# A mixture-of-experts tail by scaled, adding scatters onto residual rows in DRAM

### Which function is being tuned?

```python
def hierarchical_moe(h, ...):        # top-1 group of 4, top-2 of its 4 experts
    g_w, g_idx = lax.top_k(softmax(h @ w_gr + b_gr), 1)
    e_val, e_idx = lax.top_k(e_logits_of_that_group, 2)
    e_w = softmax(e_val) * g_w       # weight of each of a token's two experts
    for g in range(N_GROUPS):        # 16 experts, D = 1024, D_EXPERT = 256
        act = silu(h @ w_gate) * (h @ w_up) * combine   # combine: e_w or 0
        y = y + act @ w_down
    return y

x = x + mixer_sublayer_output
x = x + hierarchical_moe(rms_norm(x, ln2_g), ...)
return rms_norm(x, final_norm_g)
```

### What does the change do?

Each slot now has a row index (its token, or a spare row 512 + p for an unused slot) and a routing weight. The weight is brought into slot order by three more groups of one-hot matmuls, since it is cut into three bfloat16 parts, and multiplies the rows when they leave PSUM. The residual rows are stored into a new DRAM buffer of 640 rows; each expert's rows are scattered there with addition, every scatter after the one before has ended. The tail loads the sums into x_rows; its additions, and the scaling of two tiles by ScalarE and GpSimd, are gone.

```diff
@@ -166,9 +166,11 @@
         gsm = sb("gsm", [P, 4, TILES])
         group_exp = sb("group_exp", [P, TILES, GROUPS])
         taken = sb("taken", [P, COLS])
-        slot_to = sb("slot_to", [P, COLS + SETS], I32)
         slot_of = sb("slot_of", [P, COLS + SETS], I32)
         gather_at, scatter_at = sb("gather_at", [P, SETS], I32), sb("scatter_at", [P, SETS], I32)
+        spare_row = sb("spare_row", [P, 1])
+        weight_part, weight_rest = sb("weight_part", [P, 3, TOPK, TILES], BF16), sb("weight_rest", [P, TOPK, TILES])
+        slot_weight = sb("slot_weight", [P, COLS])
         dve_tick, pool_tick = sb("dve_tick", [1, UNITS]), sb("pool_tick", [1, 2 * SETS])
         fullest = sb("fullest", [1, 4])
         turns_i = sb("turns_i", [1, 2], I32)
@@ -217,14 +219,15 @@
         slot_hot = part(front, TOPK * TILES * P // 2).bitcast(BF16).rearrange("p (n s) -> p n s", n=TOPK * TILES)
         place_hot, place_low, place_high = (part(front, TOPK * TILES * COLS // 2).bitcast(BF16)
                                             .rearrange("p (n s) -> p n s", n=TOPK * TILES) for _ in range(3))
-        y_pairs = [set0[:, 0:2 * D], set0[:, 2 * D:4 * D], set1[:, 0:2 * D], set1[:, 2 * D:4 * D]]
+        place_weight = [part(front, TOPK * TILES * COLS // 2).bitcast(BF16)
+                        .rearrange("p (n s) -> p n s", n=TOPK * TILES) for _ in range(3)]
         bank = [ctx.enter_context(nc.psum_tensor(f"bank{i}", [P, 512], F32)) for i in range(8)]
         S, T, O_BANK, PQ, PK, PV = bank[0:2], bank[2:4], bank[4], bank[5], bank[6], bank[7]
         h2_dram = nc.dram_tensor("h2_dram", [SEQ, D], F32).ap()
-        y_dram = nc.dram_tensor("y_dram", [SEQ * TOPK, D], F32).ap()
+        sum_dram = nc.dram_tensor("sum_dram", [SEQ + P, D], F32).ap()
         x_in, gain_in, small_in = [sem(f"x_in{t}") for t in range(TILES)], sem("gain_in"), sem("small_in")
...
@@ -339,6 +343,9 @@
             for t in range(TILES):
                 sp.wait_ge(h2_ready, t + 1)
                 sp.dma_start(h2_dram[t * P:(t + 1) * P, :], h2_rows[:, t, :]).then_inc(h2_stored, 16)
+            for t in range(TILES):
+                sp.dma_start(sum_dram[t * P:(t + 1) * P, :], x_rows[:, t, :]).then_inc(x1_stored, 16)
+            sp.dma_start(sum_dram[SEQ:, :], x_rows[:, 0, :]).then_inc(x1_stored, 16)
             sp.wait_ge(h2_ready, TILES)
             sp.dma_start(gain_row[:, :], gain_final.partition_broadcast(P)).then_inc(gain_in, 16)
             sp.wait_ge(turns_ready, 1)
@@ -357,13 +364,13 @@
             for b in range(SETS):
                 sp.wait_ge(scattered[b], turns * 16)
             for t in range(TILES):
-                sp.dma_start(y_pairs[t], y_dram[t * P * TOPK:(t + 1) * P * TOPK, :]
-                             .rearrange("(p k) d -> p (k d)", k=TOPK)).then_inc(y_in[t], 16)
+                sp.dma_start(x_rows[:, t, :], sum_dram[t * P:(t + 1) * P, :]).then_inc(y_in[t], 16)
             for t in range(TILES):
                 sp.wait_ge(out_ready[t], 1)
                 sp.dma_start(out[t * P:(t + 1) * P, :], h2_rows[:, t, :]).then_inc(stored, 16)
             sp.wait_ge(stored, 16 * TILES)
             sp.wait_ge(h2_stored, 16 * TILES)
+            sp.wait_ge(x1_stored, 16 * (TILES + 1))
         @block.gpsimd
@@ -385,16 +392,18 @@
             own.mark(pool.memset(ones[:, :], 1.0))
             own.mark(pool.memset(neg_ones[:, :], -1.0))
             own.wait()
-            pool.memset(slot_to[:, COLS:], 2 * BIG).then_inc(consts_ready, 1)
+            pool.memset(slot_of[:, COLS:], BIG).then_inc(consts_ready, 1)
             pool.iota(dist_i, pattern=[[-1, SEQ]], base=SEQ - P, channel_multiplier=1).then_inc(iota_ready, 1)
             pool.iota(neg_dist, pattern=[[1, SEQ]], base=P - SEQ, channel_multiplier=-1,
                       allow_small_or_imprecise_dtypes=True).then_inc(iota_ready, 1)
             pool.iota(iota[:, :], pattern=[[1, P]], base=0, channel_multiplier=0,
                       allow_small_or_imprecise_dtypes=True).then_inc(iota_ready, 1)
-            pool.iota(token_low[:, :, :], pattern=[[1, TOPK], [0, TILES]], base=1, channel_multiplier=TOPK,
+            pool.iota(spare_row[:, :], pattern=[[1, 1]], base=SEQ + 1, channel_multiplier=1,
                       allow_small_or_imprecise_dtypes=True).then_inc(iota_ready, 1)
-            pool.iota(token_high[:, :, :], pattern=[[0, TOPK], [TOPK * P, TILES]], base=0, channel_multiplier=0,
+            pool.iota(token_low[:, :, :], pattern=[[0, TOPK], [0, TILES]], base=1, channel_multiplier=1,
+                      allow_small_or_imprecise_dtypes=True).then_inc(iota_ready, 1)
+            pool.iota(token_high[:, :, :], pattern=[[0, TOPK], [P, TILES]], base=0, channel_multiplier=0,
                       allow_small_or_imprecise_dtypes=True).then_inc(iota_ready, 1)
             for h, s in enumerate(SLOPES):
                 pool.memset(slope[:, h:h + 1], s).then_inc(iota_ready, 1)
@@ -419,7 +428,7 @@
             pool.wait_ge(h2_stored, 16 * TILES)
             pool.wait_ge(turns_ready, 1)
             turns = pool.value_load(turns_i[0:1, 0:1], min_val=EXPERT_TURNS, max_val=EXPERT_TURNS * SLOT_TURNS)
-            last_token, last_row = pool.to_reg(SEQ - 1), pool.to_reg(SEQ * TOPK - 1)
+            last_token, last_row = pool.to_reg(SEQ - 1), pool.to_reg(SEQ + P - 1)
             pool.wait_ge(slots_ready, 1)
             def gather(it, b):
@@ -438,27 +447,28 @@
                 pool.wait_ge(y0_copied, it * SETS + b + 1)
                 pool.wait_ge(y1_copied, it * SETS + b + 1)
-                own.step(pool.tensor_copy(scatter_at[:, b:b + 1], slot_to[:, bass.ds(it * SETS + b, 1)]))
+                own.step(pool.tensor_copy(scatter_at[:, b:b + 1], slot_of[:, bass.ds(it * SETS + b, 1)]))
+                if b:
+                    pool.wait_ge(scattered[b - 1], it * 16 + 16)
+                else:
+                    pool.wait_ge(scattered[SETS - 1], it * 16)
                 pool.tensor_tensor(pool_tick[:, SETS + b:SETS + b + 1], ones[0:1, 0:1], ones[0:1, 0:1], ALU.add)
-                pool.indirect_dma_start(out=y_dram, out_offset=bass.IndirectOffsetOnAxis(ap=scatter_at[:, b:b + 1].bitcast(U32), axis=0),
+                pool.indirect_dma_start(out=sum_dram, out_offset=bass.IndirectOffsetOnAxis(ap=scatter_at[:, b:b + 1].bitcast(U32), axis=0),
                                         in_=y_slot[:, b, :], in_offset=None,
-                                        bounds_check=last_row, oob_is_err=False).then_inc(scattered[b], 16)
+                                        bounds_check=last_row, compute_op=ALU.add).then_inc(scattered[b], 16)
             for b in range(SETS):
+                if b == SETS - 1:
+                    pool.wait_ge(weights_done, 1)
                 gather(0, b)
+            pool.wait_ge(x1_stored, 16 * (TILES + 1))
             with pool.Fori(0, turns) as it:
                 own.enter(it, 2 * SETS)
                 for b in range(SETS):
                     pool.wait_ge(xT_done, it * SETS + b + 1)
                     gather(it + 1, b)
                     scatter(it, b)
-
-
-            pool.wait_ge(gain_in, 48)
-            for t in range(2):
-                pool.wait_ge(scaled, t + 1)
-                pool.tensor_tensor(h2_rows[:, t, :], h2_rows[:, t, :], gain_row[:, :], ALU.mult).then_inc(out_ready[t], 1)
         @block.tensor
@@ -702,6 +712,13 @@
                     mm = pe.matmul(bank[5][:, 0:COLS], slot_hot[:, n, :], place[:, n, :],
                                    start=(n == 0 and place is place_low), stop=(n == TOPK * TILES - 1 and place is place_high))
             mm.then_inc(slots_done, 1)
+
+            for i in range(3):
+                pe.wait_ge(weights_placed, i + 1)
+                for n in range(TOPK * TILES):
+                    mm = pe.matmul(bank[6][:, 0:COLS], slot_hot[:, n, :], place_weight[i][:, n, :],
+                                   start=(n + i == 0), stop=(n == TOPK * TILES - 1 and i == 2))
+            mm.then_inc(weights_done, 1)
             XT, GU, AT, Y = bank[0:2], bank[2:4], bank[4], bank[5:7]
@@ -752,6 +769,8 @@
                     for half in range(2):
                         if c == 0 and not (isinstance(it, int) and it * SETS + b == 0):
                             pe.wait_ge((y0_copied, y1_copied)[half], it * SETS + b)
+                        elif c == 0 and half:
+                            pe.wait_ge(weights_ready, 1)
                         cols = slice(half * 512, (half + 1) * 512)
                         pe.matmul(Y[half][:, :], actT_high[:, b % 2, c, :], down_high[:, c, cols], start=(c == 0), stop=False,
                                   skip_group_check=True)
@@ -993,7 +1012,7 @@
                 act.wait_ge(y_done, it * (2 * SETS) + 2 * b + 1)
                 if not isinstance(it, int):
                     act.wait_ge(scattered[b], it * 16)
-                act.activation(y_slot[:, b, 0:512], bank[5][:, :], ACT.Copy).then_inc(y0_copied, 1)
```

(88 more changed lines are left out.)

### What does the profiler show before the change?

How to read it: one execution, slowest core, us unless ns; L and a number is a source line. 1 busy time by engine, 2 the same in 40 slices (tenths; PEclk the granted TensorE clock), 3 DMA queues, 4 the chain that set the end, 5 groups by cost and what they waited for, 6 DMA issues and landing times.

```text
span 557.0 us, 6840 instructions
## 1 busy us (share of the span) xinstructions
PE 476.8 (86%) x2134; PEld 337.3 (61%) x2134; DVE 319.6 (57%) x689; ACT 270.5 (49%) x526; POOL 104.0 (19%) x154
## 2 busy tenths in 40 slices
PE   1599999999999999998999992499999999999300
PEld 1477777767777778563554582277777777776200
DVE  3946466563747332244123537388697796996176
ACT  4534464535545663434100331287676875975132
POOL 2010000000000000000000000405555474473312
PEclk9699999999999997999999975599999999999755
DMA  7249321222212110050014082359989899820173
GB/s 264 88 144 423 144 75 38 75 64 86 76 38 75 39 38 1 0 203 24 1 28 200 0 304 111 118 186 377 362 330 395 336 388 372 319 85 18 39 297 151
DMA packets 16436, 87.88 MB, mean 158 GB/s; under 512 B 4514, under 2 KB 4642, under 8 KB 11682
## 3 DMA queue, kind: packets, MB, share of 16 engines
q1 hardware_dynamic: 11234, 79.26, 37.3%
q0 software_dynamic: 5184, 8.40, 4.2%
HBM read 85.55 MB, written 12.58 MB: 176 GB/s over the span
## 4 chain that ended last, share of the span: by engine, by line
PE 75%; DVE 11%; issue 5%; ACT 4%; DMA 3%; POOLq 0%; SPq 0%; DVEq 0%; ACTq 0%; POOL 0%
PE bank L485 25%; PE bank L617 8%; PE bank L729 4%; PE bank L735 3%; PE bank L734 3%; PE bank L736 3%; PE bank L510 3%; PE bank L587 3%; PE bank L756 3%; PE bank L521 3%; PE bank L758 3%; PE bank L760 3%; PE bank L542 2%; PE bank L714 2%; DVE x_rows L1395 2%
## 5 line engine op out<-in xcount | busy, mean ns | idle before, releaser
L617 PE MATMUL bank<-mixer_w,o_all 128*128 128x512 f32 x128 | 56.6, 596 | 1.8 <-DVE x_rows L1183 1.8
L485 PE MATMUL bank<-hT_high,w_qv_high 128*128 128x512 f32 x128 | 53.1, 415 | 1.7 <-DVE hT_low L1093 1.6
L485 PE MATMUL bank<-hT_high,w_qv_low 128*128 128x512 f32 x128 | 50.9, 398 | 0.0
L485 PE MATMUL bank<-hT_low,w_qv_high 128*128 128x512 f32 x128 | 50.9, 398 | 0.0
L853 ACT ACTIVATE attn<-attn,neg_max 128x128 f32<-128x128 f32 (+3 forms) x48 | 26.7, 558 | 48.6 <-DVE neg_max L1124 48.5
L1332 DVE TENSOR_TENSOR set_low<-set,gu_high 128x1024 fp32r<-128x1024 f32 x36 | 42.9, 1217 | 3.3 <-ACT gu_high L969 2.8
L617 PEld LDWEIGHTS bank<-mixer_w,o_all 128*128 128x128 f32 x128 | 23.9, 190 | 31.4 <-issue 28.4
L1077 DVE TENSOR_TENSOR w_qv_low<-w_raw,w_qv_high 128x1024 fp32r<-128x1024 f32 x16 | 19.6, 1223 | 39.1 <-ACT w_qv_high L809 39.1
L969 ACT ACTIVATE gu_high<-set 128x1024 fp32r<-128x1024 f32 x36 | 37.0, 1060 | 9.5 <-issue 7.3
L1183 DVE SCALAR_TENSOR_TENSOR x_rows<-bank,mix_root,x_rows 128x512 f32<-128x512 f32 x24 | 17.6, 748 | 37.2 <-PE bank L617 37.2
L734 PE MATMUL bank<-gu_high,xT_high 128*128 128x512 f32 x96 | 38.9, 405 | 0.0
(11 more groups left out here) (217 smaller groups left out, 1075.7 us busy)
## 6 DMA issues: line engine op xcount, KB each, us to landing
set<-w_expert SPq DMA_DIRECT2D x12, 2048.0 KB, 10.0
w_raw<-w_qkv SPq DMA_DIRECT2D x24, 512.0 KB, 3.5
set<-w_expert SPq DMA_DIRECT2D x12, 1024.0 KB, 11.9
attn<-w_expert SPq DMA_DIRECT2D x4, 2048.0 KB, 10.4
mixer_w<-w_out SPq DMA_DIRECT2D x1, 4096.0 KB, 14.0
attn<-w_expert SPq DMA_DIRECT2D x4, 1024.0 KB, 6.1
set<-y_dram SPq DMA_DIRECT2D x4, 1024.0 KB, 7.8
x_rows<-x SPq DMA_DIRECT2D x4, 512.0 KB, 6.6
```

Source lines behind the costliest of these rows:

```text
L485: mm = pe.matmul(dst[:, :], w_split[w][of_w][:, c, :], hT[of_h][:, c, :], start=(c + k == 0), stop=(c == KC - 1 and k == 2))
L617: mm = pe.matmul(bank[MIX_BANKS[m]][:, :], o_all[:, n, t * P:(t + 1) * P], wo[:, n, half * 512:(half + 1) * 512], start=(n == lo), stop=(n ...
```

### How fast was the old version?

| what | value |
|---|---|
| time, median of 3 runs (lowest to highest) | 558.86 (558.72 to 559.43) |
| the profiled execution: its own time, its span | 558.74, 557.0 |
| TensorE busy in the span | 476.8 (86%) |
| VectorE, ScalarE, GpSimd busy | 319.6, 270.5, 104.0 |
| chain that ended last, share of the span | TensorE 75%, VectorE 11%, ScalarE 4%, DMA 3% |
| gate and up weights of set 3 asked for in the loop, at | 392.82, 432.19, 471.60: 39.4 for 4 experts, 9.85 for one |
| software DMA queue (gathers and scatters) | 8.40 MB of 87.88 MB |

### What happened to the run time?

The edit cost 0.89% of the run time.

| | median us | lowest to highest | ratio to before, 95% interval |
|---|---|---|---|
| before, same chips | 558.79 | 557.85 to 559.43 | |
| changed kernel | 562.89 | 562.81 to 565.52 | 1.0089 (1.006 to 1.0118) |

The change makes the kernel 0.9% slower. The execution profiled took 565.52 us, with a span of 563.8 us; three others took 562.8 to 562.9 and a fourth, which is not in the median, 564.3, so single microseconds of this trace are not typical, its shape is.

A forecast was written before the change was run, and what follows sets the result against it. TensorE was taken to set the expert loop's pace, with the tail behind the last expert hidden by nothing. 558.9 - 11 (tail) + 3.5 (adding scatter) + 1 (loop traffic) is 552.4; predicted 552 us, range 546 to 561.

The forecast's parts named there:

- The tail: Behind the last expert: half the bytes, no weighted additions; 18.3 us from first load instead of 29.4, 11 us gained.
- The last scatter: Ahead of the tail loads: an adding scatter lands in 6 to 7 us, not 3.3; loads start 3 to 4 later.
- The start: Before the first expert: weight parts, 24 small matmuls and a copy, mostly within TensorE's wait for the first gather; under 0.5 us.
- The loop: In the expert loop: extra traffic on engines 0.92 busy, weights asked for almost three experts ahead; nothing to about 1 us.
- The rival named in the forecast: In the expert loop: adding scatters exceed one expert's 9.85 us, late gathers stop TensorE; about 567 us; chance of slower 0.19.

### Why was the prediction wrong?

The forecast was 552 us in a range of 546 to 561; measured were 562.89 against 558.79 before.

*The tail.* The forecast was 18.3 us from the first load to the end instead of 29.4, since half the bytes are loaded and nothing is added. The trace shows 17.7, so the tail gave 11.7 us. This step held: with plain scatters and no wait between them the kernel took 547.99 us, and with the additions, no wait and gathers issued two experts earlier 550.61.

*The last scatter.* An adding scatter was forecast to land 6 to 7 us after issue instead of 3.3, with the loads 3 to 4 us later. They start 6.05 us after it instead of 3.34, so 2.7 us later. The landing held; the delay was a little less than forecast.

*The start.* Three more groups of one-hot matmuls and a copy were to cost under 0.5 us ahead of the first expert. The first expert matmul starts at 358.19 instead of 357.90, but the first expert's result leaves PSUM at 377.66 instead of 376.14. In between TensorE's granted clock stayed longer at the lower level: 0.50 in 360 to 362 us and 0.57 in 362 to 364, against 0.80 and 1.00 in the kernel before. So this step was off too, with 1.5 us in place of 0.5; in the six variants run later, which have the same start, it was 0.5 to 1.7 us.

*The loop.* Here the step failed that expected "nothing to about 1 us" from the extra traffic, since weights are asked for almost three experts ahead. The weights indeed never made TensorE wait. But the last scatter went out at 540.03 us instead of 524.29, 15.7 us later, more than the 11.7 us that the tail gave; 14.2 us of it came after the first scatter. The sum of the forecast counted the new wait between scatters once, behind the last one, and not in the loop. The main cause of the slower kernel is that adding scatters, each waiting for the one before, take longer under the stream of weights than an expert does: between 425 and 489 us they went out 12.8 us apart, against 9.85 us for an expert. It works on two paths at once. On the first, GpSimd stands in that wait (60.9 us between 350 and 530 us) with the next gathers behind it, which then take long to land themselves (the one before the longest stop of TensorE 14 us); TensorE waited 12.2 us for gathered rows, and in the loop of the kernel before not at all. On the second, the chain of sixteen scatters is itself so long that the tail can start only at 546 us.

Either path alone keeps the time up. With the wait removed alone (a buffer for each weight set) the kernel took 560.82 us; with the gathers issued two experts earlier alone 565.28; with both 550.61. Of the two ingredients, taking away the additions alone gave 554.34, and taking away additions and wait 547.99; so each of the two spoils the loop without the other. Without the wait the additions still cost 12.8 us (560.82 against 547.99), without the additions the wait costs 6.4 (554.34 against 547.99), and together they cost 14.9, all by the medians. 2.6 us of the additions' share is the longer landing of the last scatter. The spare rows are not in it: with them dropped the kernel took 564.72, and plain scatters of all 128 rows without the wait gave 547.99. Nor is it the share of the DMA engines' time: gathers and scatters took 24.1% of it between 366 and 486 us instead of 12.2%, but 16.9% with the spare rows dropped, and that kernel was no faster.

A stop costs more than its length. TensorE idled for 6.47 us ahead of 469.90; after that the eight transposes that follow took 1.97 us together (1.04 in undisturbed steps), and the granted clock was 0.51 in 466 to 470 us and 0.63 in 470 to 474, against 1.00 in both stretches of the kernel before; 1.00 is the level of 2.4 GHz and 0.50 that of 1.2 GHz. The Trainium skill, "TensorE: Matmul & The Clock Gate", section "HAM oscillation — how this bites in real kernels", describes such a fall after waits for a DMA; the trace agrees. The last expert's result left PSUM 15.6 us later than before: 1.5 us from the start, 12.2 of waits for gathered rows, and 1.9 that are left, with the slower matmuls at the lower clock among them.

What misled: the landing time of a scatter was read from the idle end of the trace, 3.3 us. Between 366 and 486 us the same trace had 10.6 us (median) for a plain scatter, already more than the 9.85 of an expert. As long as no instruction waited for it, that cost nothing; the change made each of them a link of a chain. The rival named in the forecast was this mechanism: adding scatters slower than an expert, gathers held back behind them, 567 us. The forecast left 0.19 for any slower result, although the number for it stood in the trace.

The wait cannot simply be left out. The Trainium skill, "DMA: Bandwidth & Descriptors", section "Rules for kernel authors", says that an accumulating DMA reads its destination and writes it later, and that another write in between is lost, so that one has to wait for the earlier one's semaphore. No run here shows a lost sum; the runs without the wait gave each weight set its own buffer, and a kernel that used the result would have to add four buffers in the tail, which was not tried.

Left open: what of an adding scatter's time is the reading of the destination and what is the order of packets in the queue. That dropping a third of the queue's bytes changed nothing says only that it is neither the bytes nor the share of the engines. The runs without the wait also spread the rows over four buffers in place of one; what the buffers do alone was not measured. Also the runs of plain scatters with the wait scatter widely (549.74 to 557.25), so the shares of addition and wait are known to some 3 us only.

### What carries over to other kernels?

Before a DMA that nobody waited for becomes a link of a chain, read its landing time where it will run, in the loaded stretch, and hold it against the time of one step of the loop: above it, the chain becomes the new critical path, however short the transfer is in an idle chip. Take the long landings and not only the median: chained plain scatters landed in 9.1 us (median) between 366 and 486 us, less than the 9.85 of an expert, but the longest took 12.2, and GpSimd still waited 30.9 us for them. An engine's queue that waits for one DMA holds back everything behind it, so prefetches belong well ahead of such a wait. And when one of two causes is removed and nothing moves, remove both at once: two paths of the same length cover for one another.

### What did the runs show of the hardware?

- An adding scatter of 128 rows of 4 KB lands in about 6.0 us with the DMA engines otherwise idle, a writing one in 3.4 to 3.5, and the issuing instruction on GpSimd takes 1.61 instead of 1.02 us. With half the rows dropped the adding one still took 6.2. A gather issued about 2 us after an adding scatter lands in 3.9 us, after a writing one in 2.2.
- Under a weight stream that keeps the DMA engines at 0.98 to 1.00 busy, four buffers without waits let adding scatters and gathers pile up: between 366 and 486 us their medians to landing are 15.8 and 18.3 us, and 18.6 and 19.9 with gathers issued earlier. The Trainium skill, "DMA: Bandwidth & Descriptors", section "Issuing engines are not separate DMA queues", says that what GpSimd and SyncE issue ends on the same 16 DMA engines. The trace is in line with it: in the changed kernel a gather took 12.5 us (median) beside the weights and 3.9 when they were in.
- Scaling on the way out of PSUM is almost free: 0.69 us on ScalarE and 0.75 us on VectorE for 128 by 512, against 0.60 and 0.69 for the plain copies.
